# Sampled queries with tokens stationary, cached keys gathered in rows of sixteen, small outputs issued by SyncE

**Profile.** One profiled execution on the slowest core, in us unless ns is written; L12 is line 12 of the kernel. 1 busy time (PEld: TensorE's weight loads), 2 busy tenths in 40 slices (PEclk: granted clock), 3 DMA queues, 4 the chain that ended last, 5 costly groups with the idle time before them and its releaser, 6 DMA issues.

```text
span 1314.0 us, 15475 instructions
## 1 busy us (share of the span) xinstructions
PE 1260.2 (96%) x6359; PEld 602.6 (46%) x6359; DVE 328.0 (25%) x591; ACT 159.8 (12%) x305; POOL 84.5 (6%) x110
## 2 busy tenths in 40 slices
PE   5999999999999999999999999999999999999986
PEld 3757756763533434343443434343443434344331
DVE  2334446453311212122211212122111212122122
ACT  2213422111200000010100001010000001010001
POOL 4185500000000000000000000000000000000000
PEclk9989999899999999999999999999999999999998
DMA  9247661254476999999999999999999999999991
GB/s 317 77 140 228 197 214 43 71 229 190 201 327 255 422 413 428 429 427 429 429 427 428 429 428 428 429 428 428 429 428 427 429 429 428 427 430 429 428 413 35
DMA packets 50348, 447.63 MB, mean 341 GB/s; under 512 B 5259, under 2 KB 15031, under 8 KB 25606
## 3 DMA queue, kind: packets, MB, share of 16 engines
q1 hardware_dynamic: 43639, 427.36, 78.2%
q0 software_dynamic: 5632, 18.88, 4.6%
q10 hardware_dynamic: 1046, 0.97, 0.3%
HBM read 445.74 MB, written 1.68 MB: 341 GB/s over the span
## 4 chain that ended last, share of the span: by engine, by line
PE 77%; DMA 16%; DVE 3%; ACT 2%; issue 1%; SPq 1%; ACTq 0%; DVEq 0%
PE ps L950 19%; PE ps L1005 17%; DMA arena<-in_w_gate_up 16%; PE ps L908 10%; PE ps L776 5%; PE ps L1017 2%; PE ps L605 2%; PE ps L749 2%; DVE arena L1656 2%; PE ps L1026 1%; PE ps L492 1%; PE ps L623 1%; PE ps L1022 1%; PE ps L538 1%; PE ps L646 1%
## 5 line engine op out<-in xcount | busy, mean ns | idle before, releaser
L950 PE MATMUL ps<-arena 128*64 128x512 f32 x2048 | 451.6, 596 | 10.5 <-DMA arena<-in_w_gate_up 6.0
L950 PEld LDWEIGHTS ps<-arena 128*64 128x64 f32 x2048 | 155.7, 137 | 294.3 <-issue 294.0
L1005 PE MATMUL ps<-arena 128*64 128x512 f32 x1024 | 226.9, 601 | 4.8 <-ACT arena L1051 4.8
L1051 ACT ACTIVATE arena<-ps 128x512 f32<-128x512 f32 (+9 forms) x170 | 96.0, 582 | 526.4 <-PE ps L1005 212.8
L1005 PEld LDWEIGHTS ps<-arena 128*64 128x64 f32 x1024 | 75.0, 138 | 146.3 <-issue 145.8
L908 PE MATMUL ps<-arena 128*128 128x128 f32 (+1 forms) x768 | 136.2, 308 | 0.3 <-DVE arena L1612 0.3
L908 PEld LDWEIGHTS ps<-arena 128*128 128x128 f32 (+1 forms) x768 | 104.2, 188 | 42.2 <-issue 12.2
L1633 DVE TENSOR_SCALAR arena<-ps 128x512 f32<-128x512 f32 x32 | 22.1, 692 | 393.0 <-PE ps L950 393.0
L1653 DVE TENSOR_TENSOR arena<-arena,ps 64x512 f32<-64x512 f32 x16 | 10.9, 679 | 271.7 <-PE ps L1022 271.7
L1225 ACT ACTIVATE arena<-arena 128x512 f32<-128x512 f32 x32 | 20.2, 630 | 469.0 <-DVE arena L1633 469.0
L776 PE MATMUL ps<-arena 128*128 128x280 f32 x256 | 66.1, 414 | 0.0
(11 more groups left out here) (288 smaller groups left out, 782.2 us busy)
## 6 DMA issues: line engine op xcount, KB each, us to landing
arena<-in_w_gate_up SPq DMA_DIRECT2D x128, 2048.0 KB, 14.3
arena<-in_w_down SPq DMA_DIRECT2D x64, 2048.0 KB, 14.9
arena<-in_w_in SPq DMA_DIRECT2D x8, 1024.0 KB, 9.2
arena<-in_w_out SPq DMA_DIRECT2D x2, 2048.0 KB, 11.5
arena<-in_w_in SPq DMA_DIRECT2D x2, 1088.0 KB, 12.1
arena<-in_w_in SPq DMA_DIRECT2D x1, 2048.0 KB, 23.3
arena<-in_consts SPq DMA_DIRECT2D x1, 1104.0 KB, 8.1
arena<-in_w_uq SPq DMA_DIRECT2D x1, 768.0 KB, 14.3
```

The costliest lines, as they stand in the source:

```text
L950: m = mm(ps[SL * e:SL * e + SL, b, :], xg[:, 2 * c + kk, SL * e:SL * e + SL], w[e][:, kk, b, :], start=(c == 0 and kk == 0), stop=(c == 3 ...
L1005: m = mm(ps[SL * e:SL * e + SL, u, :], hidT[:, 4 * c + kk, SL * e:SL * e + SL], w[e][:, kk, u, :], start=(c == 0 and kk == 0), stop=(c == ...
L1051: return act.activation(out, in_, ACT.Copy)
```

**Old kernel.**

| what | value |
|---|---|
| time, median of 3 runs (lowest to highest) | 1309.61 us (1309.55 to 1309.8) |
| the profiled execution: its own time, its span | 1315.77 us, 1314.0 us |
| TensorE busy (PE) | 1260.2 us, 96% of the span |
| VectorE, ScalarE, GpSimd busy | 328.0, 159.8, 84.5 us |
| mean granted TensorE clock | 0.983 of full speed |
| moved by DMA | 447.63 MB, 341 GB/s over the span |
| the chain that ended last | PE 77%, DMA 16%, DVE 3%, ACT 2% |

**Task.**

```python
q = (rmsnorm(cq, q_norm_g) @ w_uq).reshape(B, L, N_HEADS, QK_DIM)     # 8 heads, 64 + 32
q_rope = rope(q[..., NOPE_DIM:], pos)
q_lat = jnp.einsum('blhn,hnc->blhc', q[..., :NOPE_DIM], w_uk)          # 64 -> 256 per head
...
past = (cache_ckv[l][page_table].reshape(Bd, n_pages * PAGE_SIZE, KV_RANK),    # 8 x 2048 x 256
        cache_krope[l][page_table].reshape(Bd, n_pages * PAGE_SIZE, ROPE_DIM)) # 8 x 2048 x 32
s_past = einsum('bqhc,bkc->bhqk', q_lat, ckv_past) + einsum('bqhr,bkr->bhqk', q_rope, kr_past)
o = softmax(concat(s_past, s_new) * ATTN_SCALE) @ concat(ckv_past, ckv_new)
...
x = x + merged @ w_out
x = x + moe(rmsnorm(x, norm2_g), ...)                                  # top 4 of 32 experts
```

**Patch.** The latent queries of the sampled tokens: the tokens are stationary (32 columns, the 8 sampled among them) and w_uk is streamed, 256 columns for each head, heads in four strips of 32 partitions; the result is copied by ScalarE and turned by four transposes placed before the last third of the values products. The gather: an index for each partition and batch, rows of 16 keys, so two indirect DMAs for each batch. VectorE's index arithmetic follows (a masked sum over the page table). The small outputs are issued by SyncE. Two semaphores are merged into one.

```diff
-         ("diag", NB * H), ("headsel", H), ("mod32", 1), ("block", 4))
+         ("diag", NB * H), ("headsel", H), ("mod8", 1), ("page_of", PAGES), ("block", 4))
...
-        cache_c_rows = a["cache_ckv"].rearrange("l n (q i) c -> (l n q) (i c)", i=4)
-        cache_r_rows = a["cache_krope"].rearrange("l n (q i) c -> (l n q) (i c)", i=4)
+        cache_c_rows = a["cache_ckv"].rearrange("l n (q i) c -> (l n q) (i c)", i=16)
+        cache_r_rows = a["cache_krope"].rearrange("l n (q i) c -> (l n q) (i c)", i=16)
...
 @block.sync
+            sp.wait_ge(prow_ready, 1)
+            sp.dma_start(o["pool_p"][0, 0, :, :], p_rows).then_inc(out_small, 16)
+            sp.dma_start(o["pool_s"][0, :, HIST - 1, :], s_rows).then_inc(out_small, 16)
+            sp.wait_ge(cout_ready, 3)
+            for dst, col, n in (("ckv", 0, C), ("krope", C, R)):
+                sp.dma_start(o[dst + "_p"][0, 0, 0:P, :], c_out[:, 0, col:col + n]).then_inc(out_small, 16)
...
 @block.gpsimd
-                for s in range(4):
-                    off = bass.IndirectOffsetOnAxis(ap=idx[:, 4 * b + s:4 * b + s + 1], axis=0)
-                    pool.indirect_dma_start(cache_c[u][:, 4 * C * s:4 * C * s + 4 * C], None, cache_c_rows, off
-                                            ).then_inc(in_cache[u], 16)
-                    pool.indirect_dma_start(cache_r[u][:, 4 * R * s:4 * R * s + 4 * R], None, cache_r_rows, off
-                                            ).then_inc(in_cache[u], 16)
+                off = bass.IndirectOffsetOnAxis(ap=idx[:, b:b + 1], axis=0)
+                pool.indirect_dma_start(cache_c[u], None, cache_c_rows, off).then_inc(in_cache[u], 16)
+                pool.indirect_dma_start(cache_r[u], None, cache_r_rows, off).then_inc(in_cache[u], 16)
...
 @block.tensor
             for h in range(H):
-                for k in range(CT):
-                    m = mm(ps[:, 7, (k * H + h) * NB:(k * H + h) * NB + NB], w_uk[:, h, P * k:P * k + P],
-                           qT[0:NO, h, LP:T], start=True, stop=True)
+                r, g = 32 * (h % 4), h // 4
+                m = mm(ps[r:r + 32, 7, C * g:C * g + C], qT[0:NO, h, 2 * P:TQ], w_uk[:, h, :], start=True, stop=True)
             m.then_inc(pe_ql, 1)
...
             for t in range(NT):
                 rows = ROWS[t] if t < 2 else LAST
+                if t == 2:
+                    pe.wait_ge(q_rows_ready, 1)
+                    for g in range(2):
+                        for k in range(CT):
+                            m = nc.tensor.transpose(ps[:, 7, C * g + P * k:C * g + P * k + P],
+                                                    q_rows[:, C * g + P * k:C * g + P * k + P], ident)
+                    m.then_inc(pe_ql, 1)
...
-                pe.wait_ge(in_cache[u], 128 * loads)
+                pe.wait_ge(in_cache[u], 32 * loads)
...
 @block.scalar
+            act.wait_ge(pe_ql, 1)
+            copy(q_rows, ps[:, 7, :]).then_inc(q_rows_ready, 1)
             for j in range(6):
                 act.wait_ge(pe_v, j + 1)
...
-            act.wait_ge(prow_ready, 1)
-            act.dma_start(o["pool_p"][0, 0, :, :], p_rows).then_inc(out_small, 16)
-            act.dma_start(o["pool_s"][0, :, HIST - 1, :], s_rows).then_inc(out_small, 16)
-            act.wait_ge(cout_ready, 3)
-            for dst, col, n in (("ckv", 0, C), ("krope", C, R)):
-                act.dma_start(o[dst + "_p"][0, 0, 0:P, :], c_out[:, 0, col:col + n]).then_inc(out_small, 16)
...
 @block.vector
-            for g in range(4):
-                q = slice(32 * g, 32 * g + 32)
-                dve.tensor_scalar(idx[q, :], pt[q, g::4], 32.0, const["mod32"][q, :], ALU.mult, ALU.add
-                                  ).then_inc(idx_ready, 1)
+            link(dve.tensor_tensor(pt_own, pt.rearrange("p (b s) -> p b s", b=NB),
+                                   const["page_of"].unsqueeze(1).to_broadcast([P, NB, PAGES]), ALU.mult))
+            link(dve.tensor_reduce(page, pt_own, AX.X, ALU.add))
+            dve.tensor_scalar(idx, page, 8.0, const["mod8"], ALU.mult, ALU.add).then_inc(idx_ready, 1)
...
-            dve.wait_ge(pe_ql, 2)
+            dve.wait_ge(pe_ql, 3)
             dve.wait_ge(zeros_ready, 4)
             for k in range(CT):
-                dve.tensor_copy(qL[:, k, :, 0:H], ps[:, 7, k * 64:k * 64 + 64].rearrange("p (h b) -> p b h", h=H)
+                dve.tensor_copy(qL[:, k, :, 0:H].rearrange("p b (g j) -> p g j b", g=2),
+                                ps[:, 7, :].rearrange("p (g k j n) -> p g k j n", g=2, k=CT, j=4)[:, :, k, :, LAST:LAST + NB]
                                 ).then_inc(ql_ready, 1)
```

More of the change, by code:

```diff
@@ L140, in build @@
         small2 = at(take(64), 64)
-        idx = at(take(NB * 4), NB * 4).bitcast(U32)
+        idx = at(take(NB), NB).bitcast(U32)
+        page = at(take(NB), NB)
         pt = at(take(NB * PAGES), NB * PAGES).bitcast(I32)
@@ L160, in build @@
         qRb = at(take(NBUF * 4 * 32), NBUF * 4 * 32).rearrange("p (u i h) -> p u i h", u=NBUF, i=4)
+        pt_own = qRb.rearrange("p u i h -> p (u i h)")[:, 0:NB * PAGES].rearrange("p (b s) -> p b s", b=NB)
         probs0 = take(2 * 512)
@@ L166, in build @@
         sig = at(sig0, 2 * T).rearrange("p (k t) -> p k t", k=2)
+        q_rows = at(probs0, 512)
         probs_s, probsT_s = at(probs0, 512), at(probs0 + 512, 512)
@@ L219, in build @@
         ident = const["ident"]
-        in_x, in_const, in_vec, in_g2 = sem("in_x"), sem("in_const"), sem("in_vec"), sem("in_g2")
+        in_x, in_const, in_vec, in_pt_g2 = sem("in_x"), sem("in_const"), sem("in_vec"), sem("in_pt_g2")
         in_qkv = [sem("in_qkv_a"), sem("in_qkv_b")]
-        in_uq, in_uk, in_uv, in_pool, in_p, in_hist, in_pt = (
-            sem(n) for n in ("in_uq", "in_uk", "in_uv", "in_pool", "in_p", "in_hist", "in_pt"))
+        in_uq, in_uk, in_uv, in_pool, in_p, in_hist = (
+            sem(n) for n in ("in_uq", "in_uk", "in_uv", "in_pool", "in_p", "in_hist"))
         in_gab = [sem(f"in_gab{j}") for j in range(4)]
@@ L253, in build @@
             sem(n) for n in ("pe_cout", "cout_ready", "pe_prow", "prow_ready"))
-        pe_ql, ql_ready = sem("pe_ql"), sem("ql_ready")
+        pe_ql, q_rows_ready, ql_ready = sem("pe_ql"), sem("q_rows_ready"), sem("ql_ready")
         pe_kt, kt_act, kt_dve, q_batch, s_done, s_max, e_ready = (
@@ L315, in _ @@
             sp.dma_start(o["pool_s"][0, :, 0:HIST - 1, :], a["state_pool"][0, :, 1:HIST, :]).then_inc(out_small, 16)
+            sp.wait_ge(prow_ready, 1)
[4 more added lines that the diff above has]
+                sp.dma_start(o[dst + "_p"][0, 0, 0:P, :], c_out[:, 0, col:col + n]).then_inc(out_small, 16)
+                sp.dma_start(o[dst + "_p"][0, 0, P:2 * P, :], c_out[:, 1, col:col + n]).then_inc(out_small, 16)
+                sp.dma_start(o[dst + "_p"][0, 0, 2 * P:LP, :], c_out[0:LAST, 2, col:col + n]).then_inc(out_small, 16)
+                sp.dma_start(o[dst + "_s"][0, :, 0, :], c_out[LAST:LAST + NB, 2, col:col + n]).then_inc(out_small, 16)
             for j in range(4):
@@ L402, in _ @@
             pool.memset(ones, 1.0).then_inc(ones_ready, 1)
-            pool.wait_ge(idx_ready, 4)
+            pool.wait_ge(idx_ready, 1)
             def start_cache(b):
                 u = b % NBUF
-                for s in range(4):
-                    off = bass.IndirectOffsetOnAxis(ap=idx[:, 4 * b + s:4 * b + s + 1], axis=0)
-                    pool.indirect_dma_start(cache_c[u][:, 4 * C * s:4 * C * s + 4 * C], None, cache_c_rows, off
-                                            ).then_inc(in_cache[u], 16)
-                    pool.indirect_dma_start(cache_r[u][:, 4 * R * s:4 * R * s + 4 * R], None, cache_r_rows, off
-                                            ).then_inc(in_cache[u], 16)
+                off = bass.IndirectOffsetOnAxis(ap=idx[:, b:b + 1], axis=0)
+                pool.indirect_dma_start(cache_c[u], None, cache_c_rows, off).then_inc(in_cache[u], 16)
+                pool.indirect_dma_start(cache_r[u], None, cache_r_rows, off).then_inc(in_cache[u], 16)
             start_cache(0)
@@ L1056, in _ @@
             act.dma_start(pt, a["page_table"].rearrange("(a b) s -> a (b s)", a=1).to_broadcast([P, NB * PAGES])
-                          ).then_inc(in_pt, 16)
+                          ).then_inc(in_pt_g2, 16)
             act.wait_ge(in_x, 80)
@@ L1096, in _ @@
                      ).then_inc(v_ready, 1)
-            act.wait_ge(prow_ready, 1)
-            act.dma_start(o["pool_p"][0, 0, :, :], p_rows).then_inc(out_small, 16)
-            act.dma_start(o["pool_s"][0, :, HIST - 1, :], s_rows).then_inc(out_small, 16)
-            act.wait_ge(cout_ready, 3)
-            for dst, col, n in (("ckv", 0, C), ("krope", C, R)):
-                act.dma_start(o[dst + "_p"][0, 0, 0:P, :], c_out[:, 0, col:col + n]).then_inc(out_small, 16)
-                act.dma_start(o[dst + "_p"][0, 0, P:2 * P, :], c_out[:, 1, col:col + n]).then_inc(out_small, 16)
```

(19 more changed lines are left out.)

**After the run.** The edit hardly moved the run time (-0.39%).

| what | before | after |
|---|---|---|
| median of 20 runs (lowest to highest) | 1309.86 us (1304.68 to 1316.74) | 1307.09 us (1299.17 to 1310.0) |
| ratio of the runs, 95% interval | | 0.9961 (0.9942 to 0.9979), 5.1 us less |
| the profiled execution: time, span | 1315.77, 1314.0 us | 1301.44, 1299.6 us |
| GpSimd busy | 84.5 us | 39.3 us |

The medians are 2.8 us apart and the two profiled spans 14.4 us, and neither is the gain: executions of one kernel differ by over 10 us, and those of the changed kernel fall into two groups, eight of the 20 at 1299.17 to 1303.58 us and twelve at 1306.95 to 1310.0 us, so that a median is that of the larger group. What the change did is read from stages of the traces.

What follows compares the result with a forecast made beforehand. TensorE's path from the sampled queries to the second part of the first cached-attention batch was taken as the bound; 3.5 + 2.1 - 1.0 + 1.7 = 6.3 us, less half a microsecond held back, gave 1303.8 us, range 1301.5 to 1307.0.

Steps and rivals of the forecast that it cites:

- Queries in four strips: Sampled queries on TensorE: sixteen 8-column products become eight of 256 columns in four strips, 1.4 us with rope; gain 3.5 us.
- No fall of the clock: Value products on TensorE: without the long run of 8-column products the clock stays up; they take 2.1 us less.
- Four transposes: Added on TensorE between the value products; eight were taken to cost 1.97 us, so a loss of 1.0 us.
- The outputs: With SyncE issuing them instead of ScalarE, TensorE's 1.7 us wait for ScalarE's first copy after the rope keys goes.
- the statement that the path does not wait for GpSimd: Gathers in fewer, longer rows free GpSimd, which TensorE's path does not wait for; no gain counted.
- The way to "slower": Long-row gathers land later, each of five batches gathered inside the loop waits some 2 us; 1313 us; slower had chance 0.04.
- The half microsecond held back for later falls of the clock: Half a microsecond taken back from the 6.3 us sum for clock falls that may land elsewhere, giving 1303.8 us.

**Why the prediction was right, and where it was not.**

The main cause of the measured outcome is 7.07 us taken off TensorE's path between the head queries and the first batch of the cached attention: 37.63 us before, 30.56 after, and 30.6 in a second trace of the changed kernel. The 5.1 us of the measured ratio has an interval of 2.7 to 7.6 us, and the 8.4 us of a repetition one of 5.0 to 11.8; both contain it. The forecast was 5.8 us less, 1303.8; the ratio 0.9961 makes 1304.5 of the 1309.61 us before. The median alone, 1307.09 us, would not tell, since a repetition of the same kernel has one of 1300.93.

The terms, as forecast and as the traces have them:

- Queries in four strips, forecast 3.5 us. Sixteen products of 8 columns and the product for the rope part took 4.92 us; eight of 256 columns and the rope product take 1.36. Gain 3.56. The forecast took its size from the score stage's products in strips, scaled by columns.
- No fall of the clock, forecast 2.1 us. The twelve values products took 12.64 us with the clock at 0.50 for much of the stretch and take 10.6 us at 1.00. Gain 2.0. That the run of tiny products is the cause was an inference then; it is shown now, since with the same products spread between the values products the clock stayed at 1.00 and the front was 1.25 us shorter. With the new queries alone the front was 5.15 us shorter.
- Four transposes, forecast a loss of 1.0 us, cost 0.44. This term was mis-sized by a misreading: the row of 1.97 us that it came from was taken for eight transposes, two records each, but it holds sixteen. A transpose is one record: a batch's four transposes of rope keys show as x4, its sixteen of the first two parts as x16, and the four new ones as x4. Four sixteenths of 1.97 us are 0.49.
- The outputs, forecast 1.7 us. TensorE's second pair of key transposes came 4.06 us after the first before and comes 2.2 us after it now; with the outputs alone moved to SyncE the front was 1.89 us shorter. SyncE's later loads were not late for it: no later stage is more than 0.5 us longer than before.

These make 3.56 + 2.0 - 0.44 + 1.84 = 7.0 where 6.3 was forecast.

Two steps failed. One is the price of the transposes, 1.0 us where 0.44 was measured.

The other is the statement that the path does not wait for GpSimd, which put the gathers at nothing. It holds for the kernel before, and with the long gathers alone nothing was gained (front 0.33 us longer). But with the front shortened and the old gathers kept, the fourth batch waited 1.12 us for its rows, since GpSimd's queue (eight DMAs for each batch and the pooling work) had become as long as the path. The sum does not show it, because neither the kernel before nor the changed one waits there; it is what the other parts would have lost without the long gathers. The forecast took slack from the old schedule and kept it for a schedule that was 7 us shorter. The way to "slower" that the forecast named, long gathers that land so late that each batch waits some 2 us, did not come: they land a median of 8.2 us (latent rows) and 8.6 us (rope rows) after their issue, and no batch waits for them.

The half microsecond held back for later falls of the clock was the right kind of caution, and small. Mean granted clocks tell it: in the trace before, the fall among queries and values products alone is (0.38 + 0.50 + 0.50 + 0.32) x 2 us = 3.4 us of clock lost in 1314, or 0.0026. Over 31 runs of the changed kernel the mean clock is 0.9895 and over the 53 runs of the one before that have a clock on record 0.9877, 0.0018 apart. The rest, 0.0008, went to more falls elsewhere; at the 1.0 to 1.2 us for each 0.001 that runs of one kernel show among themselves, an estimate of 0.9 us. The mean times of the same runs, 1304.4 and 1310.7 us, are 6.4 us apart, where 7.0 - 0.9 = 6.1. The forecast's 5.8 came as near as that partly by luck: its terms were 0.7 us too small together, and what it held back 0.4 us too small.

What stays open is which executions take which later falls, and why. Over the 31 runs the time follows the mean clock (1.0 us for each 0.001), so these falls go with the spread of 10 us, beside which a front gain of 1.25 us did not show in ten runs. One place to look is twelve products of 16 columns in the prompt's attention, which the change leaves as they are: a fall comes at the end of them at 294 us in the trace before and none at 286 us in the trace after.

**What to carry to other kernels.**

A run of products with very few columns can cost twice: its own time, and a fall of TensorE's clock that the next products pay, while the busy share stays at 100%. Here the run of sixteen 8-column products brought the fall in each of the three traces that have it, and a later run of twelve 16-column products was followed by one in two traces of eight. Stream the long side, or put wide products between. An engine whose idle time costs nothing keeps that freedom only as long as the path does not get shorter, so ask for each helper engine how much slack is left after the gain. When executions spread by more than the effect, compare stages of traces from one landmark to the next, and let the medians only confirm.

**What the runs showed of the hardware.**

- The clock fell to 0.50, the 1.2 GHz level, in a stretch where TensorE's busy column reads 2.00 of 2.00 us; what it had done before was sixteen products of 8 columns in one run. The Trainium skill, page "TensorE: Matmul & The Clock Gate", section "What's actually happening", says that recent activity of the array sets its clock and that the number of slow products varies between runs of one kernel. The traces agree that what the engine did before sets the clock: with the same sixteen products spread between 512-column products the clock stayed at 1.00. They agree on the variation too: runs of the changed kernel went from 1299.17 us at a mean clock of 0.994 to 1310.0 at 0.985. A full busy column did not mean a full clock.
- An indirect DMA of 128 rows holds GpSimd for some 0.95 us, and in a sequence 0.30 more pass before the next, whether a row of latents has 4 KB (median 0.943 us before) or 16 KB (0.944 after). Forty-eight fewer of them are 45.2 us of GpSimd (84.5 against 39.3). The Trainium skill, page "DMA: Bandwidth & Descriptors", section "SWDGE vs HWDGE vs iDMA", says that a GpSimd core computes such descriptors in software. The traces agree in that GpSimd is busy at each of these DMAs; that its time goes by their number and not by their bytes is what the two medians show.
- ScalarE's ten output DMAs held its queue for 0.3 to 0.5 us each, and its copies stood behind them; on SyncE the same ten took as long (0.32 to 0.44 us) with nothing behind them that was late for it.
